# A decoder block's kernel: bf16 copies of the weights stored over five tiles, and another order of the first tile's start

## The diff under test

The stores are spread over five tiles: 3 blocks in the first, then 5, 7, 8 and 3. The tile given for WO and WG counts from the first tile; as their first use is in the second, they are stored in the use of that number less one. A block is loaded by a casting DMA in every tile up to the one that stores it. The first tile's stream of blocks becomes INP half 0, F, INP half 1, Q, ...; its norm is done by blocks of 128 tokens (square, rsqrt, norm, transpose each), and the matmuls of INP half 0 for a block follow as soon as it is transposed. The load of gpre_b and ident is issued behind the first block of x, and GpSimd no longer waits for the third block of x ahead of its second casting load.

```diff
@@ stream of blocks
         new, old = g < NT, g > 0
-        if new:
+        if new and not old:
+            stream += [BLK_INP] + two(BLK_F) + [BLK_INP + 1]
+        elif new:
             stream += two(BLK_F)
         if old:
             stream += two(BLK_WO)
-        if new:
+        if new and old:
             stream += two(BLK_INP)
         if old:
             stream += two(BLK_WG)
@@ -188,7 +190,18 @@
     uses = {}
     for i, b in enumerate(stream):
         uses.setdefault(b, []).append(i)
-    stored_at = {b: u[min(b % 2, len(u) - 1)] for b, u in uses.items()}
+    store_tiles = (
+        (BLK_U, BLK_AA, BLK_WB),
+        (BLK_WO, BLK_Q, BLK_ZA, BLK_V, BLK_WA),
+        (BLK_F + 1, BLK_INP, BLK_WG, BLK_ZB, BLK_U + 1, BLK_AB, BLK_WB + 1),
+        (BLK_F, BLK_WO + 1, BLK_INP + 1, BLK_Q + 1, BLK_ZA + 1, BLK_V + 1, BLK_AA + 1, BLK_WA + 1),
+        (BLK_WG + 1, BLK_ZB + 1, BLK_AB + 1),
+    )
+    stored_at = {}
+    for g, blks in enumerate(store_tiles):
+        for b in blks:
+            u = uses[b]
+            stored_at[b] = u[min(g - (1 if b >= BLK_WO else 0), len(u) - 1)]
 
     def is_cast(i):
         return i <= stored_at[stream[i]]
@@ TensorE, ahead of the loop over the tiles
         pe.wait_ge(d_a, 16 * 2)
+        tr_h(0, 0)
+        tr_h(0, 1)
+        i, w = next_block()
         for tb in range(NB):
-            tr_h(0, tb)
+            wait_evac(("hT", 0, tb))
+            token_major_half("INP", 0, hT, 0, tb, w)
+            if tb + 2 < NB:
+                tr_h(0, tb + 2)
+        wdone[i] = fill[("INP", 0, 3, 0)]
 
         for g in range(NT + 1):
             new, old, nxt = g < NT, g > 0, g + 1 < NT
@@ TensorE, INP in the loop
             if new:
-                for half in range(2):
+                for half in range(0 if old else 1, 2):
                     i, w = next_block()
                     for tb in range(NB):
                         token_major_half("INP", g, hT, half, tb, w)
@@ ScalarE
-        for tb in range(NB):
-            x_square(0, tb)
-        for tb in range(NB):
-            ev_h(0, tb)
+        x_square(0, 0)
+        x_square(0, 1)
+        ev_h(0, 0)
+        x_square(0, 2)
+        ev_h(0, 1)
+        x_square(0, 3)
+        ev_inp(0, 0)
+        ev_h(0, 2)
+        ev_inp(0, 1)
+        ev_h(0, 3)
+        ev_inp(0, 2)
+        ev_inp(0, 3)
...
@@ VectorE, h_norm
-            if tb == 0:
-                dve.wait_ge(s_xr, g + 1)
+            if g == 0:
+                dve.wait_ge(s_xr, tb + 1)
+            elif tb == 0:
+                dve.wait_ge(s_xr, g + NB)
@@ GpSimd
-            pool.wait_ge(s_xe, g + 1)
+            pool.wait_ge(s_xe, g + NB)
             rsqrt(st_x(g, 2), st_x(g, 1), 4).then_inc(s_xr, 1)
+
+        def first_x_rsqrt(tb):
+            pool.wait_ge(s_xsq, tb + 1)
+            pool.tensor_scalar(out=st_x(0, 1)[:, tb:tb + 1], in0=st_x(0, 0)[:, tb:tb + 1], scalar1=EPS, scalar2=None,
+                               op0=ALU.add).then_inc(s_xe, 1)
+            pool.wait_ge(s_xe, tb + 1)
+            rsqrt(st_x(0, 2)[:, tb:tb + 1], st_x(0, 1)[:, tb:tb + 1], 1).then_inc(s_xr, 1)
 
...
         cast_load(0)
-        pool.wait_ge(d_x[0][2], 16)
         cast_load(1)
         pool.wait_ge(s_cD, 3)
-        x_rsqrt(0)
+        first_x_rsqrt(0)
+        first_x_rsqrt(1)
         cast_load(2)
+        first_x_rsqrt(2)
+        first_x_rsqrt(3)
         cast_load(3)
         for g in range(NT + 1):
             new, old, nxt = g < NT, g > 0, g + 1 < NT
+            if not old:
+                casts_after(g, BLK_INP, (0,))
             casts_after(g, BLK_F)
             if old:
                 for tb in range(NB):
...
             else:
-                casts_after(g, BLK_INP)
+                casts_after(g, BLK_INP, (3,))
@@ SyncE
-        load_x(0)
+        sp.dma_start(out=X[0][:, 0, :], in_=x_d[0:128, :]).then_inc(d_x[0][0], 16)
         sp.dma_start(out=gpre_b[:, :], in_=gpre_d).then_inc(d_a, 16)
         sp.dma_start(out=ident[:, :], in_=ident_d).then_inc(d_a, 16)
+        for tb in range(1, NB):
+            sp.dma_start(out=X[0][:, tb, :], in_=x_d[tb * 128:(tb + 1) * 128, :]).then_inc(d_x[0][tb], 16)
```

More of the change, by code:

```diff
@@ L620, in _ @@
                 decays(g, 0)
-                ev_inp(g, 0)
-                ev_inp(g, 1)
                 if old:
+                    ev_inp(g, 0)
+                    ev_inp(g, 1)
                     ev_x1(g - 1, 0)
@@ L626, in _ @@
                 decays(g, 1)
-                ev_inp(g, 2)
-                ev_inp(g, 3)
+                if old:
+                    ev_inp(g, 2)
+                    ev_inp(g, 3)
                 if old:
```

## What the kernel has to compute

```python
h = rms_norm(x, g_pre)
u, v, z_a, q, f, inp, z_b, a_a, a_b = split(h @ w_in)          # 9 x 1024 columns
y_a = (gmlp_spatial_gating(gelu(u), gelu(v), ...) * silu(z_a)) @ w_branch_a
forget = lb + (1 - lb) * sigmoid(f); k = 1 - forget
o = hgrn2_chunked(silu(q), k, log(forget), inp)                # inp: the values
y_b = (rms_norm(o, hgrn_norm_g) * silu(z_b)) @ w_branch_b
merged = sigmoid(a_a) * y_a + sigmoid(a_b) * y_b
x = x + rms_norm(merged @ w_out, g_post)
x = x + rms_norm((p @ w_ple) * sigmoid(x @ w_ple_gate + b_ple_gate), g_ple)
```

## The kernel as it stood

| | |
|---|---|
| median of 3 runs | 3315.08 us (3314.22 to 3317.94) |
| profiled execution, slowest of 8 cores | 3312.3 us |
| spans of the cores | 3295.5 to 3312.3 us, mean granted clock 0.988 to 0.991 |
| TensorE busy (core 5) | 3210.0 us, 97% |
| VectorE, ScalarE, GpSimd busy | 1824.6, 1733.6, 702.3 us |
| casting loads, plain loads, stores of weights | 39, 377, 26, of 1 MB in SBUF each |
| TensorE busy in 0 to 40, 40 to 120, 120 to 400 us | 14.1, 79.6, 230.5 us |
| TensorE busy in 440 to 760 us | 320 us |
| DMA engines' busy share, 0 to 240 us and 480 to 520 us | 0.87 to 1.01; 0.57 |
| one tile in the steady state | 200 us (the stretch from 440 us repeats at 640 us) |

### Profiler output for the unedited kernel

The page is one execution under the profiler, slowest core; times in us unless marked ns, Lnnn a source line. Parts: engine busy times, 40 slices in busy tenths (PEclk is TensorE's granted clock), DMA queues, the critical chain, the costliest instruction groups (busy, mean ns, idle before and its releaser), DMA issues.

```text
span 3312.3 us, 58465 instructions; the slowest of 8 cores (3295.5 to 3312.3 us)
## 1 busy us (share of the span) xinstructions
PE 3210.0 (97%) x18657; PEld 1589.3 (48%) x18657; DVE 1824.6 (55%) x2940; ACT 1733.6 (52%) x3597; POOL 702.3 (21%) x797
## 2 busy tenths in 40 slices
PE   6878999999999999999999999999999999999996
PEld 3434444545454454544545454454544545454453
DVE  3445455665545665555665555665555665555654
ACT  5425446365553745546465563755546465553642
POOL 0112122221221212222121222212221121222213
PEclk9989999999999999999999999999999999999998
DMA  9995876345353533545345453543536345353432
GB/s 199 196 197 148 229 202 211 131 154 181 140 182 146 186 143 140 184 144 190 140 145 182 148 182 141 179 149 136 193 137 198 136 141 186 146 189 140 169 128 77
DMA packets 86551, 541.71 MB, mean 164 GB/s; under 512 B 10096, under 2 KB 10352, under 8 KB 29680
## 3 DMA queue, kind: packets, MB, share of 16 engines
q1 hardware_dynamic: 78048, 492.10, 42.1%
q0 software_dynamic: 8208, 45.88, 8.7%
HBM read 523.00 MB, written 60.82 MB: 176 GB/s over the span
## 4 chain that ended last, share of the span: by engine, by line
PE 90%; DMA 7%; issue 1%; ACT 1%; DVE 1%; POOL 1%; SPq 0%; POOLq 0%; DVEq 0%; ACTq 0%
PE ps_PB L254 50%; PE ps_PB L264 31%; DMA s_wslot<-wblk 4%; PE ps_PB L271 3%; DMA wsc<-s_wslot 2%; PE ps_PB L393 2%; PE ps_PB L338 1%; PE ps_PB L328 1%; DMA s_wslot<-wsc 1%; PE ps_PB L330 1%; PE ps_PB L312 1%; DMA s_X<-x 1%; PE ps_PB L297 0%; PE ps_PB L299 0%; POOL s_stat L1050 0%
## 5 line engine op out<-in xcount | busy, mean ns | idle before, releaser
L254 PE MATMUL ps_PB<-s_hT,s_wslot 128*128 128x512 bf16 x6144 | 1384.5, 380 | 9.6 <-DMA s_wslot<-wblk 4.3
L254 PEld LDWEIGHTS ps_PB<-s_hT,s_wslot 128*128 128x128 bf16 x6144 | 589.5, 98 | 679.5 <-issue 21.6
L264 PE MATMUL ps_PB<-s_wslot,s_hT 128*128 128x512 bf16 x3072 | 703.4, 381 | 13.9 <-DMA s_wslot<-wblk 13.9
L264 PEld LDWEIGHTS ps_PB<-s_wslot,s_hT 128*128 128x128 bf16 x3072 | 293.3, 98 | 338.9 <-issue 19.7
L1050 POOL TENSOR_TENSOR s_stat<-s_stat,s_neghalf 128x1 f32<-128x1 f32 (+2 forms) x272 | 270.2, 994 | 44.7 <-POOL s_stat L1091 13.3
L819 DVE TENSOR_TENSOR s_Am<-ps_PB,s_trim 128x512 bf16<-128x512 f32 x128 | 82.4, 686 | 351.6 <-PE ps_PB L299 351.6
L264 PE MATMUL ps_PB<-s_wslot,s_vx 128*128 128x512 bf16 x1024 | 244.5, 382 | 8.1 <-DMA s_wslot<-wblk 8.1
L264 PE MATMUL ps_PB<-s_wslot,s_gz 128*128 128x512 bf16 x1024 | 227.8, 384 | 20.1 <-DMA s_wslot<-wblk 17.4
L610 ACT ACTIVATE s_A<-ps_PB 128x512 f32<-128x512 f32 x128 | 76.4, 597 | 299.0 <-PE ps_PB L254 299.0
L254 PE MATMUL ps_PB<-s_gz,s_wslot 128*128 128x512 bf16 x1024 | 228.7, 379 | 0.1
L254 PE MATMUL ps_PB<-s_A,s_wslot 128*128 128x512 bf16 x1024 | 226.2, 379 | 2.3 <-DMA s_wslot<-wblk 2.3
(11 more groups left out here) (103 smaller groups left out, 4215.8 us busy)
## 6 DMA issues: line engine op xcount, KB each, us to landing
s_wslot<-wsc SPq DMA_DIRECT2D x377, 1024.0 KB, 5.1
s_wslot<-wblk POOLq DMA_DIRECT2D x39, 1024.0 KB, 17.4
s_X<-x SPq DMA_DIRECT2D x64, 512.0 KB, 9.0
y<-s_X SPq DMA_DIRECT2D x64, 512.0 KB, 10.3
wsc<-s_wslot SPq DMA_DIRECT2D x26, 1024.0 KB, 13.9
s_pT<-p POOLq DMA_DIRECT2D x16, 256.0 KB, 8.5
s_gpre_b<-gpre_b SPq DMA_DIRECT2D x1, 512.0 KB, 16.3
s_gpost_b<-gpost_b SPq DMA_DIRECT2D x1, 512.0 KB, 23.2
```

What stands on the lines that cost most here:

```text
L254: m = pe.matmul(PB[b][:, :], w[:, kc, cb * 128:(cb + 1) * 128], rhs[:, kc, :], start=kc == 0, stop=kc == 7)
L264: m = pe.matmul(PB[b][:, :], lhs[:, kc, tb * 128:(tb + 1) * 128], w[:, kc, :], start=kc == 0, stop=kc == 7)
```

## Timing with the edit

The kernel now needs 1.4% more time.

| | before | after |
|---|---|---|
| median, runs side by side | 3317.9 us | 3363.3 us |
| ratio of the times | 1 | 1.0145 (1.013 to 1.016) |
| profiled execution, slowest core | 3312.3 us | 3360.3 us |
| casting loads, plain loads, stores of weights | 39, 377, 26 | 77, 339, 26 |

The kernel is 45 us slower where 15 us less was forecast; the time lies outside the range. (Some executions of every kernel here were disturbed, with one die at a lower granted clock; ratios are of undisturbed ones, the kernel with the stores changed alone has only two of those and is given by them, and the traced execution of the kernel with ZB stored first, 3345.5 us, lost its extra time only after 3000 us, behind all that is read from it.)

What follows compares the result with a forecast made beforehand. TensorE bounds the kernel, nearly always busy from 400 us on; before that, weights arrive late. Losses of 78 us against 90 give about 12 us, plus a little for less conflict: 15 us gained, 3300 us, range 3281 to 3318.

Steps and rivals of the forecast that it cites:

- The step that failed: TensorE's waits at ZB, its loads issued behind the last addition to X: 11 us in tiles two and three, 3 in the next two.
- the clock: Lowered clock that goes with TensorE's early waits: 4 us of the 78 us of losses.
- less conflict: Less traffic in conflict: a little on top of the 12 us gain, making 15 us.
- The third tile was counted too cheap: Third tile, casting loads up from 2 to 18: a loss of 14 us, with some 11 us of waiting at ZB.
- Fewer stores in the first tile: First tile loses 8 of 11 stores, 25 us less traffic; with the new start, second tile begins 24 us sooner.
- The new start: First tile: by blocks, the norm and a half of INP fit ahead of the first F, worth some 11 us.
- The prediction's other worry: Second tile near the DMA engines' limit: 23 casts and 8 other blocks, 177 us, and x and y, against 200 us.
- The prediction's way to a slower kernel: Four casts queued at ZB and V and WG pairs stall TensorE, 45 and 25 us: 3330 us; slower 0.12.

## Looking back

### Why the prediction was wrong

**The main cause of the loss: ZB's casting loads, issued too late.** In every tile in which ZB is still a casting load, GpSimd issues it only behind its four additions to X, 16 us after the slot is free (305.1 against 289.05 us in the second tile) and 2 us after TensorE has finished Q and wants it. TensorE waited 14.6, 16.2, 11.4 and 7.4 us there, 49.6 us in four tiles against 4.7 us in one before. Shown both ways: issuing the same loads after the first addition left 0.9 us of these waits and took the ratio to the kernel before from 1.0145 to 1.0022; storing ZB in the first tile instead of U and AA, with the number of casting loads and of stores in each tile unchanged, took it to 1.0013; and making nothing but ZB late in the kernel before, five casting loads more, gave 1.0123, while five more for U gave 1.0000. The Trainium skill ("PSUM — Partial Sum Buffer", section "Engine vs sequencer instructions") says that GpSimd's queue is strict FIFO, and its page "DMA: Bandwidth & Descriptors" ("Anatomy of one DMA — SWDGE (gpsimd) path") that a semaphore wait happens on the issuing sequencer and not in the DMA engines. By that rule nothing can overtake the additions; the trace agrees, with four loads leaving together at 305.1 us.

**The step that failed: the size of that term.** The prediction had the mechanism, but read from one wait of 4.7 us that a wait would be 11 us in the second and third tile and 3 us in the next two, 28 us in all. Measured were 49.6 us. The old wait of 4.7 us was for ZB's half 1 alone, which TensorE reaches only after the 8 us that half 0 takes (half 0 was a plain load there). So the price for half 0 is the 4.7 us and that head start, about 13 us, and 14.6 and 16.2 us were measured. For the tiles with half 1 alone, 3 us was less than the one row there was; 11.4 us and 7.4 us were measured. The time from issue to use is no constant either: for half 1 it was 10.4 us in that row (325.2 to 335.6 us) and 15.8 and 11.8 us in the fourth and fifth tile of the changed kernel (762.1 to 777.8 us, 974.5 to 986.3 us).

**The whole sum.** The prediction had the second tile begin 24 us sooner, and 30, 14 and 6 us lost in the second, in the third, and in the fourth and fifth tile together, with 4 us for the clock: 54 us. Counted from the start of F (207.2 us in the second tile, 452.6 us in the third) these tiles took 46, 32 and 22 us more than the steady 199 us, clock included: 100 us; and the second tile began 11.6 us sooner. So the tiles were put 46 us too low, the gain ahead of them 12 us too high, and 3 us were added for less conflict: 61 us, about the distance between the 15 us less that were forecast and the 45 us more that were measured.

**The third tile was counted too cheap.** The loss there was put at 14 us; the tile took 32 us more than the steady 199 us (from WO to WO 231.6 us). Besides the 16.2 us at ZB there were 5.8 us at WG and 3.7 us at a later block, and the granted clock was 0.79 from 520 to 560 us, a mix of the levels of 1.2 and 2.4 GHz, where it was 1.00 before: 16 matmuls behind the longest wait took 6.20 us, against 3.62 us otherwise. WG's loads too are issued behind four steps of GpSimd, but there it cost little: they left 3 us after WO had ended (483.2 against 480.2 us) and took 18 us to their use at 501.4 us, with the DMA engines busy 0.98 of that time.

```profile
483.24 1.16 POOL L1089 DMA_DIRECT2D s_wslot<-wblk  x2
...
480.22 3.62 PE L277 MATMUL ps_PB<-s_wslot,s_hT 128*128 128x512 bf16 x15
```

So at most 3 of the 5.8 us are late issue; the rest goes with DMA engines that are full. With ZB issued early the third tile still took 221.7 us. That remainder is why neither mended kernel beats the one before: the fewer stores of the first tile bring 14.1 us by the second tile's WO with the early issue, and 13.1 us with ZB stored first, and the third tile, with 18 casting loads instead of 2, takes 22.5 and 15.9 us back. How the waits at its later blocks divide between late issue and traffic was not tested.

**Fewer stores in the first tile: right way, smaller.** 24 us were forecast for stores and start together. The second tile's F began 11.6 us sooner (207.2 against 218.7 us) and its WO 17.0 us (233.2 against 250.1 us). All of it is the stores': with their tiles changed alone F began at 203.9 and WO at 230.2 us, with the new start alone at 221.1 and 255.0 us. The 25 us of the DMA engines' time that was taken away brought 15 us.

**The new start: 11 us forecast, nothing measured.** Alone it ran at 1.0002 of before (0.9991 to 1.0013). The step assumed that the blocks of x and the first weights would come as before. But the second casting load was no longer held back and x's second block stood behind gpre_b and ident, and that block came at 24.6 us instead of by 8 us (which of the two did it was not tested); INP's half ran until 39.4 us, and F began 9.5 us later than before for 6.9 us of INP done.

**The traffic near the limit: not what decided.** The prediction's other worry was 23 casting loads in the second tile and queued loads. In the fourth and fifth tile the DMA engines were busy 0.70 and 0.71 of the time in the changed kernel and in the one with early issue, and TensorE was busy 349.1 and 369.0 us of 370. The prediction's way to a slower kernel gave 3330 us with the four queued loads at ZB as the cause; that is the place, but the cost recurs where a single casting load is issued late, in tiles that have the DMA engines busy 0.53 of the time on the average. Traffic has a part in each wait all the same: while TensorE waited at ZB the engines were full or nearly so (1.01 and 0.97 of the time in the second and fourth tile, 1.02 with the single load), and a load issued late shares them with the loads behind it, the stores of y and the load of p. How a wait divides between the late start and this sharing was not tested; the early issue hid both.

### What to carry to other kernels

A load that is issued by an engine with other work is as late as the work in front of it: before more loads are put on such an engine, take each place in its program where one will be issued, and set the time at which the engine gets there against the time at which the slot is free and the time at which the data is needed. A late load is paid for in each further tile it is extended to: 4.7 us in one tile here became 7.4 to 16.2 us in each of four. What is saved in a start-up stage must be followed to the stage where the steady state begins, since here 17 us gained were followed by 62 us lost. When the blocks of a stream can be treated differently, let those that the busy engine issues late be the first to move to the other queue.

### What the runs showed of the hardware

A casting load of a block took 14 us from issue to the start of its matmuls with no other casting load near it (761.4 to 775.6 us, in the kernel with only ZB late) and 12.5 us with three behind it (305.1 to 317.6 us, in the changed kernel), both with the load of p just ahead. The DMA engines spend 6.2 us on one (60.6% of 640 us for 65.3 MB in the changed kernel), so issue to use was about twice the engines' time. Both loads shared the engines, which were busy 1.02 and 1.01 of these stretches; no run shows a casting load alone on them. It is the time from issue to use, and not the engines' time, that has to fit.

```profile
q0 software_dynamic: 9457, 65.29, 60.6%
q1 hardware_dynamic: 8352, 39.08, 17.4%
```

(The changed kernel's queues in 0 to 640 us: packets, MB written, share of 16 engines, to be read against the earlier trace rows.)
